# Units of seven products: sums of products made in PSUM, partial sums copied by ScalarE

## The chip, the cores and the metric

The kernel runs on one core of a Trainium2 chip. Its engines have a queue each and run side by side: TensorE (PE; its weight loads are shown as PEld), VectorE (DVE), ScalarE (ACT), GpSimd (POOL) and SyncE (SP, which issues the transfers of weights here). The metric is the device time of one execution in microseconds, the median of the runs shown.

## The reference

A decoder trunk of two layers over 512 tokens of width 1024. What the change touches is the feed-forward part, of which each layer has two (four in all), with width 2816:

```
def swiglu(h, w_gate, w_up, w_down):
    return (jax.nn.silu(h @ w_gate) * (h @ w_up)) @ w_down

for i in range(DEPTH):
    x = x + 0.5 * swiglu(rms_norm(x, ffn1_norm[i]), ffn1_w_gate[i], ffn1_w_up[i], ffn1_w_down[i])
    ...   # token mixing: attention, gating, pooling, one output projection
    x = x + 0.5 * swiglu(rms_norm(x, ffn2_norm[i]), ffn2_w_gate[i], ffn2_w_up[i], ffn2_w_down[i])
return rms_norm(x, final_norm)
```

## The kernel before

**Split operands.** Each float32 operand is split into a high part, which ScalarE makes with a copy that rounds, and a low part, the remainder, which VectorE makes with a subtraction. A product of two blocks is then three matmuls: high x high, high x low and low x high.

**Units.** The columns of `w_gate` and `w_up` are taken 256 at a time; a unit is one such piece, gate units and up units by turns, and two of them are a pair. An FFN has eleven pairs in three parts (`PART_PAIRS`), of three, four and four pairs; behind each part stands its share of the down projection in four steps `d`. The first part computes its units plainly (`columns`, matmuls of 512 columns). Parts two and three, called blocks below, have eight units each and compute every unit with seven products in place of eight (a Strassen-Winograd scheme, `unit7`): the input is cut into A11, A12, A22 and sums S1 to S4, the weights into B11, B21, B22 and sums T1 to T4. One `product` is 12 matmuls of 256 columns. Over four FFNs there are 64 such units in eight blocks.

**TensorE's stream in a unit, before.** P1 = A11 B11 into the third quarter of `side`, P2 = A12 B21 into the second quarter of `psum`, then S2 T2, S3 T3 and S1 T1 into the first, third and fourth quarters of `psum`, then A22 T4 and S4 B22 into the first two quarters of `side`. Each product has a quarter of its own, so TensorE waits in a unit only for weights (`part_made`, `split_made`) and, at its start, for the quarters of two units ago (`evacuated`, `side_evacuated`; `psum` and `side` have two buffers each).

**What VectorE does in a unit n, before**, in the order of its queue: the remainders of unit n+1's first weights (`lo_first`, two instructions); the addition of `p1_copy` to two products, which makes the first output block and `u2`; the rest of unit n+1's remainders (`lo_rest`); the addition of `u2` to two products (`u34`); the last quarter of the output; the remainder of a finished pair (`act_lo_part`); the weight sums of unit n+2 (`t_sums`, three instructions, which wait for that unit's load); the two middle quarters of the output; after an up unit the gating product. In the last unit of a block there is no unit n+1 in the block: `split_d(k, 0)`, the remainder of the first block of down weights, stands in place of `lo_first`.

**What ScalarE does in a unit n, before**: the silu of the last gate unit or the high part of the last pair; one copy of P1 to `p1_copy` (the only product that it copies); the high parts of unit n+1's last weights (`hi_rest`), or, in the last unit of a block, the high part of the first down weights (`split_d(k, 0)`, written to `hi_d`); the high parts of unit n+2 (`hi_b1`, `hi_t123`).

**Loads.** SyncE loads a unit's weights, 1 MB, into one of three buffers. From the fourth unit of a block on, the load of unit n waits until unit n-3 is done (`free7`), so it is issued at the start of unit n-2 and lands within it.

All queues run in program order, and an instruction that waits holds up what stands behind it on its engine.

Of the kernel before, what the change touches and what calls it, by code (L numbers as in the profile page):

```python
# [22 lines left out]
ALU = mybir.AluOpType  # L23
ACT = mybir.ActivationFunctionType

P = 128
# [49 lines left out]
def trunk(nc, x, ffn1_norm, ffn1_w_gate, ffn1_w_up, ffn1_w_down, mix_norm, w_in, b_gate, b_ln_g,  # L76
# [46 lines left out]
    with ExitStack() as ctx:  # L123
# [41 lines left out]
        u2, p1_copy = wide[:, 0:HALF], wide[:, HALF:2 * HALF]  # L165
        u34 = acc
# [130 lines left out]
        p1_copied = sem("p1_copied")  # L297
# [236 lines left out]
        def _(pe):  # L534
# [83 lines left out]
            def product(o, col, x, w_h, w_l):  # L618

                for k in range(KH):  # L620
                    b = slice((x * KH + k) * HALF, (x * KH + k + 1) * HALF)
                    for n, (l, r) in enumerate(((w_h, s_hi), (w_h, s_lo), (w_l, s_hi))):
                        mm = nc.tensor.matmul(o[:, col:col + HALF], l(k), r[:, b], start=k == 0 and n == 0,  # L623
                                              stop=k == KH - 1 and n == 2)
# [332 lines left out]
        def _(act):  # L957
# [72 lines left out]
            def ffn(layer, gain, last):  # L1030
# [55 lines left out]

                def up_hi(i):
                    counts["ev1"].next()
                    counts["se1"].next()
                    act.wait_ge(act_made, counts["act"].next())  # L1090
                    nc.scalar.activation(pair(act_hi, i), us[:, :], ACT.Copy).then_inc(act_hi_made, 1)
# [17 lines left out]
                for b, (p0, p1) in enumerate(PART_PAIRS):  # L1109
                    n0, k = PART_AT[b], 2 * (p1 - p0)  # L1110
                    if b > 0:
                        for n in range(n0, n0 + k):
                            m = counts["unit7"].now()
                            counts["unit7"].next()
                            if n == n0:

                                done(n - 1)
                                hi_b1(n + 1)
                                hi_t123(n + 1)
                            elif n % 2:  # L1120
# [14 lines left out]
                            if n < n0 + k - 2:  # L1135
                                act.wait_ge(product_done, 6 * m + 2)
# [3 lines left out]
                            counts["unit"].next()  # L1140
                        up_hi(p1 - p0 - 1)
# [78 lines left out]
            for layer in range(DEPTH):  # L1220
# [86 lines left out]
                counts["sd1"].next()  # L1307

# [92 lines left out]
        def _(dve):  # L1401
# [3 lines left out]
                                           "l0", "l1", "l2", "s_hi", "t", "acc_hi")}  # L1405
# [124 lines left out]
            def ffn(layer, own, gain, last):  # L1530
# [43 lines left out]
                def act_lo_part(i):  # L1574
                    dve.wait_ge(act_hi_made, counts["act_hi"].next())
                    nc.vector.tensor_tensor(pair(act_lo, i), us[:, :], pair(act_hi, i).bitcast(F32),
                                            ALU.subtract).then_inc(act_ready, 1)

                def inner(i):
# [17 lines left out]
                    nc.vector.tensor_tensor(us[:, :], us[:, :], gs[:, :], ALU.mult).then_inc(act_made, 1)  # L1597
                    act_lo_part(i)
                    behind_pair(i)

                def t_sums(n):
                    w_raw, w_lo_, t, t_lo, w = buffers7(n, s0)
# [7 lines left out]
                    dve.wait_ge(t_made, counts["t"].next())  # L1610
                    nc.vector.tensor_tensor(tile7(t, T4_), b[:, 1, :, 0, :], tile7(t, T2_), ALU.subtract).then_inc(t_made, 1)
# [29 lines left out]
                def two_halves(t):  # L1641
                    return t.rearrange("p (h t) -> p h t", h=2)

                def twice(t):
                    return t.unsqueeze(1).broadcast_to([P, 2, HALF])

                def unit7(b, n, n0, k, pending):
# [30 lines left out]
                for b, (p0, p1) in enumerate(PART_PAIRS):  # L1678
                    n0, k = PART_AT[b], 2 * (p1 - p0)
                    if b > 0:  # L1680
                        pending = None
                        for n in range(n0, n0 + k):
                            unit7(b, n, n0, k, pending)
                            pending = (n - n0) // 2 if n % 2 else None
                        act_lo_part(p1 - p0 - 1)
# [385 lines left out]
```

## Time and profile before

| | us |
|---|---|
| median of three runs | 2287.36 (2287.18 to 2287.74) |
| span of the profiled execution, first to last instruction | 2285.9 |
| median less that span | 1.46 |
| TensorE busy | 2275.0 |
| VectorE busy | 1529.1 |
| ScalarE busy | 849.6 |

The profiled execution was not timed apart from its span; the 1.46 us is the part of a run that lies around the span, if the profiled execution is taken to be a run like the others. Matmuls are pipelined and the ends of their records overlap the next ones, so distances are read from start to start. "Granted clock" is the share of TensorE's full 2.4 GHz that the chip let through.

### The profile page before, as it was taken

What the parts mean: (1) busy time and instruction counts of PE and PEld (TensorE: products, weight loads), DVE (VectorE), ACT (ScalarE), POOL (GpSimd) and SP (SyncE); (2) the same over time, 40 slices, a digit from 0 to 9 for tenths busy, and PEclk for the clock granted to TensorE, in tenths of its full rate; (3) what the DMA queues carried; (4) which work ended last, traced back from release to release, by engine and by line L of the source; (5) the groups of instructions that cost most, each with busy time, mean ns of one, the idle gap of its engine ahead of it and who ended that gap; (6) DMA issues with size and microseconds to landing.
All of it is one profiled execution on the core that took longest, in us unless ns stands there. A gap on an engine that the chain in (4) does not pass through costs nothing.

```text
span 2285.9 us, 31530 instructions
## 1 busy us (share of the span) xinstructions
PE 2275.0 (100%) x13549; PEld 1998.1 (87%) x13549; DVE 1529.1 (67%) x1721; ACT 849.6 (37%) x937; POOL 30.8 (1%) x70
## 2 busy tenths in 40 slices
PE   9999999999999999999999999999999999999998
PEld 7898998888888888989888989889888888899897
DVE  6895977455544568959668959665554355698694
ACT  5343433323522334424334434332244224344342
POOL 5000000000000000000000000000000000000000
PEclk9999999999999999999999999999999999999999
DMA  5324233322222423323223333332212333233232
GB/s 162 97 93 129 75 111 115 93 74 66 79 83 87 129 85 100 111 92 112 94 90 112 94 111 94 110 115 84 83 51 79 96 118 99 79 108 128 75 113 72
DMA packets 231393, 222.68 MB, mean 97 GB/s; under 512 B 4208, under 2 KB 229600, under 8 KB 231264
## 3 DMA queue, kind: packets, MB, share of 16 engines
q1 hardware_dynamic: 225744, 215.29, 30.0%
q10 hardware_dynamic: 5520, 5.51, 0.7%
q8 instruction: 100, 1.64, 0.3%
q14 instruction: 29, 0.24, 0.0%
HBM read 218.69 MB, written 2.10 MB: 97 GB/s over the span
## 4 chain that ended last, share of the span: by engine, by line
PE 99%; DVE 1%; ACT 0%; issue 0%; DVEq 0%; POOL 0%; POOLq 0%
PE psum L571 56%; PE psum L623 16%; PE side L623 12%; PE psum L837 6%; PE psum L771 2%; PE side L571 1%; PE psum L583 1%; PE side L894 1%; PE side L854 1%; PE side L874 0%; PE side L879 0%; PE side L781 0%; PE side L753 0%; PE side L862 0%; PE psum L698 0%; PE side L792 0%
## 5 line engine op out<-in xcount | busy, mean ns | idle before, releaser
L571 PE MATMUL psum<-h_hi,w_hi 128*128 128x512 f32 x944 | 369.5, 391 | 0.2 <-DVE wide L1446 0.2
L571 PE MATMUL psum<-h_hi,w_lo 128*128 128x512 f32 x944 | 367.4, 389 | 0.0
L571 PE MATMUL psum<-h_lo,w_hi 128*128 128x512 f32 x944 | 367.3, 389 | 0.0
L1424 DVE TENSOR_TENSOR w_lo<-raw,w_hi 128x2048 fp32r<-128x2048 f32 (+2 forms) x127 | 248.4, 1956 | 100.2 <-ACT w_hi L970 99.4
L970 ACT ACTIVATE w_hi<-raw 128x2048 fp32r<-128x2048 f32 (+2 forms) x127 | 208.6, 1642 | 246.9 <-PE psum L571 219.8
L623 PE MATMUL psum<-s_hi,hi 128*128 128x256 f32 x1024 | 289.8, 283 | 0.0
L623 PE MATMUL psum<-s_lo,hi 128*128 128x256 f32 x1024 | 289.8, 283 | 0.0
L571 PE MATMUL psum<-act_hi,w_lo 128*128 128x512 f32 x704 | 273.9, 389 | 0.0
L1068 ACT ACTIVATE hi<-t_sum 128x1536 fp32r<-128x1536 f32 (+1 forms) x128 | 134.2, 1055 | 264.7 <-DVE t_sum L1608 264.7
L571 PE MATMUL psum<-act_hi,w_hi 128*128 128x512 f32 x576 | 224.1, 389 | 0.0
L571 PE MATMUL psum<-act_lo,w_hi 128*128 128x512 f32 x576 | 224.1, 389 | 0.0
L623 PE MATMUL psum<-s_hi,t_lo 128*128 128x256 f32 x768 | 217.3, 283 | 0.0
L623 PE MATMUL side<-s_lo,hi 128*128 128x256 f32 x768 | 217.3, 283 | 0.0
L623 PE MATMUL side<-s_hi,hi 128*128 128x256 f32 x768 | 217.3, 283 | 0.0
L571 PEld LDWEIGHTS psum<-h_hi,w_hi 128*128 128x128 f32 x944 | 177.2, 188 | 37.8 <-issue 0.7
L571 PEld LDWEIGHTS psum<-h_lo,w_hi 128*128 128x128 f32 x944 | 177.2, 188 | 37.3 <-issue 0.7
L571 PEld LDWEIGHTS psum<-h_hi,w_lo 128*128 128x128 f32 x944 | 177.2, 188 | 36.8
L623 PEld LDWEIGHTS psum<-s_hi,hi 128*128 128x128 f32 x1024 | 196.6, 192 | 0.0
L623 PEld LDWEIGHTS psum<-s_lo,hi 128*128 128x128 f32 x1024 | 196.6, 192 | 0.0
L1489 DVE SCALAR_TENSOR_TENSOR xT<-psum,xT 128x1024 f32<-128x1024 f32 x53 | 64.9, 1224 | 139.6 <-PE psum L571 139.3
L571 PEld LDWEIGHTS psum<-act_hi,w_lo 128*128 128x128 f32 x704 | 132.1, 188 | 27.4
L623 PEld LDWEIGHTS side<-s_hi,hi 128*128 128x128 f32 x768 | 147.4, 192 | 0.3
(272 smaller groups left out, 4342.2 us busy)
## 6 DMA issues: line engine op xcount, KB each, us to landing
raw<-in_ffn_w_up_dram SPq DMA_DIRECT2D x44, 1024.0 KB, 5.4
raw<-in_ffn_w_gate_dram SPq DMA_DIRECT2D x43, 1024.0 KB, 5.4
raw<-in_w_in_dram SPq DMA_DIRECT2D x42, 1024.0 KB, 5.3
raw<-in_ffn_w_down_dram SPq DMA_DIRECT2D x32, 1024.0 KB, 5.2
raw<-in_ffn_w_down_dram SPq DMA_DIRECT2D x16, 768.0 KB, 4.5
raw<-in_w_in_dram SPq DMA_DIRECT2D x24, 512.0 KB, 4.2
raw<-in_w_out_dram SPq DMA_DIRECT2D x8, 1024.0 KB, 5.3
raw<-in_w_proj_b_dram SPq DMA_DIRECT2D x8, 512.0 KB, 3.5
```

What stands on the lines that cost most here:

```text
L571: mm = nc.tensor.matmul(dst[:, c * S:(c + 1) * S], l[:, a], r[:, b], start=first and k == ks[0] and n == 0, stop=last and k == ks[-1] and ...
L583: mm = nc.tensor.matmul(o, l[:, k * P:(k + 1) * P], r[:, k * S:(k + 1) * S], start=(k == 0 and n == 0), stop=(k == KD - 1 and n == 2))
L623: mm = nc.tensor.matmul(o[:, col:col + HALF], l(k), r[:, b], start=k == 0 and n == 0, stop=k == KH - 1 and n == 2)
L771: mm = nc.tensor.matmul(d, l[:, k * S + t * P:k * S + (t + 1) * P], r[:, b], start=(k == 0 and m == 0), stop=(k == KD - 1 and m == 2))
L837: mm = nc.tensor.matmul(psum[0][:, c * S:(c + 1) * S], l[:, k * UNIT_N + c * P:k * UNIT_N + (c + 1) * P], r[:, k * S:(k + 1) * S], start=( ...
L854: nc.tensor.matmul(outs[b][h * HQ:(h + 1) * HQ, col:col + k1 - k0], t[rows_of(b), q + h * HQ:q + (h + 1) * HQ], t[rows_of(b), k + k0:k + k ...
L894: mm = nc.tensor.matmul(side[1][rows_of(b), KEYS + q0:KEYS + q1], v[:, col:col + HEAD_DIM], pT[b][:, c0:c0 + q1 - q0], start=(m == 0), sto ...
L970: nc.scalar.activation(w_hi[s][:, 0:k * n], raw[s][:, 0:k * n], ACT.Copy).then_inc(hi_made, 1)
L1068: nc.scalar.activation(dst, src, ACT.Copy).then_inc(hi_made, 1)
L1424: nc.vector.tensor_tensor(w_lo[s][:, a], raw[s][:, a], w_hi[s][:, a].bitcast(F32), ALU.subtract).then_inc(split_made, 1)
L1489: i_ = nc.vector.scalar_tensor_tensor(x_, src, scale, x_, ALU.mult, ALU.add)
```

## The change

The seven products of a unit stay, with their matmuls, and so do all loads. They are put in another order, and TensorE adds products onto others that stand in PSUM. The order is now:

1. A11 B11 into the first quarter of `psum`
2. A12 B21 into the first quarter of `side`
3. S2 T2 added onto 1, after ScalarE has copied 1 to `p1_copy`
4. S1 T1 into the third quarter of `side`
5. S3 T3 added onto 1 + 3, after ScalarE has copied that sum to `u2`
6. S4 B22 added onto 4, after ScalarE has copied 4 to `p5_copy`
7. A22 T4 added onto 1 + 3 + 5, after VectorE has added `p5_copy` to that sum and written it as the last quarter of the output (`corner_made`)

VectorE loses two additions of 128x512 and keeps one of 128x256 (the corner) and one of 128x512 (`side_out`, two quarters of the output). The second quarter of the output is taken by ScalarE straight from `psum` in the next unit (`take_last`), through the silu for a gate unit. The silu of a gate unit is therefore made in three pieces. `t_sums` is cut in two: the first two sums stand ahead of the corner, the last behind it. The gating product moves to the start of the next unit. In the last unit of a block, ScalarE's `split_d(k, 0)` stands behind its three copies, and VectorE's stands ahead of the corner.

```
--- before.py
+++ after.py
...
 # TensorE, product(): start=not add and k == 0 and n == 0
+            def product(o, col, x, w_h, w_l, add=False):
...
 # TensorE, unit7()
                 pe.wait_ge(part_made, 3 * m + 1)
-                product(o2, 2 * HALF, A11_, w(B11_), b_lo(0, 0)).then_inc(product_done, 1)
-                product(o, HALF, A12_, w(B21_), b_lo(1, 0)).then_inc(product_done, 1)
+                product(o, 0, A11_, w(B11_), b_lo(0, 0)).then_inc(product_done, 1)
+                product(o2, 0, A12_, w(B21_), b_lo(1, 0)).then_inc(product_done, 1)
                 pe.wait_ge(part_made, 3 * m + 2)
-                product(o, 0, S2_, w(T2_), t_lo(T2_)).then_inc(product_done, 1)
-                product(o, 2 * HALF, S3_, w(T3_), t_lo(T3_)).then_inc(product_done, 1)
-                product(o, 3 * HALF, S1_, w(T1_), t_lo(T1_)).then_inc(product_done, 1)
+                pe.wait_ge(product_copied, 3 * m + 1)
+                product(o, 0, S2_, w(T2_), t_lo(T2_), add=True).then_inc(product_done, 1)
+                product(o2, 2 * HALF, S1_, w(T1_), t_lo(T1_)).then_inc(product_done, 1)
+                pe.wait_ge(product_copied, 3 * m + 2)
+                product(o, 0, S3_, w(T3_), t_lo(T3_), add=True).then_inc(product_done, 1)
+                unit()
+                pe.wait_ge(product_copied, 3 * m + 3)
+                product(o2, 2 * HALF, S4_, w(B22_), b_lo(1, 1), add=True).then_inc(product_done, 1)
                 pe.wait_ge(part_made, 3 * m + 3)
-                product(o2, 0, A22_, w(T4_), t_lo(T4_)).then_inc(product_done, 1)
-                unit()
-                product(o2, HALF, S4_, w(B22_), b_lo(1, 1)).then_inc(unit_done, 1)
+                pe.wait_ge(corner_made, m + 1)
+                product(o, 0, A22_, w(T4_), t_lo(T4_), add=True).then_inc(unit_done, 1)
...
 # ScalarE
+                def copy_product(to, from_, products):
+                    act.wait_ge(product_done, products)
+                    nc.scalar.activation(to, from_, ACT.Copy).then_inc(product_copied, 1)
+
+                def take_last(n):
+                    done(n)
+                    t, f = (us, ACT.Copy) if n % 2 else (gs, ACT.Silu)
+                    nc.scalar.activation(t[:, HALF:2 * HALF], psum[n % 2][:, 0:HALF], f).then_inc(evacuated[n % 2], 1)
...
                             if n == n0:
-
                                 done(n - 1)
                                 hi_b1(n + 1)
+                            else:
+                                take_last(n - 1)
+                                act.wait_ge(side_evacuated[1 - n % 2], counts[f"se{1 - n % 2}"].next())
+                                if n % 2:
+                                    silu_rest()
+                            copy_product(p1_copy, psum[n % 2][:, 0:HALF], 6 * m + 1)
+                            if n == n0:
                                 hi_t123(n + 1)
-                            elif n % 2:
-
-                                counts["ev0"].next()
-                                act.wait_ge(side_evacuated[0], counts["se0"].next())
-                                silu()
-                            else:
+                            elif n % 2 == 0:
                                 up_hi((n - n0) // 2 - 1)
-                            act.wait_ge(product_done, 6 * m + 1)
-                            nc.scalar.activation(p1_copy, side[n % 2][:, S:S + HALF], ACT.Copy).then_inc(p1_copied, 1)
+                            copy_product(u2, psum[n % 2][:, 0:HALF], 6 * m + 3)
+                            copy_product(p5_copy, side[n % 2][:, 2 * HALF:3 * HALF], 6 * m + 4)
                             if n < n0 + k - 1:
-                                if n > n0:
-                                    done(n - 1)
                                 hi_rest(n + 1)
                             else:
                                 split_d(k, 0)
...
 # VectorE, unit7()
+                    if pending is not None:
+                        times_gate()
                     if n < n0 + k - 1:
                         lo_first(n + 1)
                     else:
                         split_d(k, 0)
-                    dve.wait_ge(product_done, 6 * m + 3)
-                    dve.wait_ge(p1_copied, m + 1)
-                    chain(nc.vector.tensor_tensor(wide[:, :].rearrange("p (q t) -> p q t", t=HALF)[:, 0:3 + 4 * s:2 + 4 * s, :],
-                                                  two_halves(psum[s][:, 0:S]), twice(p1_copy), ALU.add))
+                    if n > n0:
+                        done()
+                    if n < n0 + k - 2:
+                        t_sums_first(n + 2)
+                    dve.wait_ge(product_done, 6 * m + 5)
+                    dve.wait_ge(product_copied, 3 * m + 3)
+                    dve.wait_ge(act_made, counts["act"].now())
+                    dve.wait_ge(act_ready, counts["act_lo"].now())
+                    nc.vector.tensor_tensor(dst[:, 3 * HALF:], psum[s][:, 0:HALF], p5_copy, ALU.add).then_inc(corner_made, 1)
+                    counts[f"ev{s}"].next()
+                    if n < n0 + k - 2:
+                        t_sum_last(n + 2)
                     if n < n0 + k - 1:
                         lo_rest(n + 1)
-                    dve.wait_ge(product_done, 6 * m + 5)
-                    chain(nc.vector.tensor_tensor(two_halves(u34[:, :]), two_halves(psum[s][:, S:2 * S]), twice(u2), ALU.add))
-                    evac(s, nc.vector.tensor_tensor(dst[:, 3 * HALF:], psum[s][:, 3 * HALF:], u34[:, 0:HALF], ALU.add))
+                    dve.wait_ge(product_done, 6 * m + 6)
+                    side_out(s, nc.vector.tensor_tensor(two_blocks(dst), two_blocks(side[s][:, :]), two_halves(wide[:, 0:S]), ALU.add))
                     if pending is not None:
                         act_lo_part(pending)
-                    if n < n0 + k - 2:
-                        t_sums(n + 2)
-                    done()
-                    v_ = side_out(s, nc.vector.tensor_tensor(dst[:, HALF:3 * HALF], side[s][:, 0:S], u34[:, :], ALU.add))
-                    if s == 1:
-                        dve.wait_ge(side_evacuated[1], v_)
-                        dve.wait_ge(silu_made, counts["silu"].next())
-                        nc.vector.tensor_tensor(us[:, :], us[:, :], gs[:, :], ALU.mult).then_inc(act_made, 1)
```

## Rows read from the trace of the kernel before

**Rows 1.** The page: busy us of each engine, share of the span, instructions.

```profile
PE 2275.0 (100%) x13549; PEld 1998.1 (87%) x13549; DVE 1529.1 (67%) x1721; ACT 849.6 (37%) x937; POOL 30.8 (1%) x70
```

**Rows 2.** Chain in order of time, first FFN: start us, us, what.

```profile
114.35 5.76 PE psum L623 x48
124.43 5.76 PE psum L623 x48
...
193.55 43.55 PE psum L571 x192
```

**Rows 3.** Instructions in order of time, before the units: TensorE waits for VectorE.

```profile
27.50 0.69 DVE L1769 TENSOR_TENSOR acc<-squares 128x512 f32<-128x512 f32 x1
...
28.24 1.12 PE L598 MATMUL side<-acc,ones 128*128 128x512 f32 x2 [1.26 <-DVE acc L1769]
```

**Rows 4.** Busy time by engine in the first block of units.

```profile
112.50:193.55 81.05, 81.05 (x675) 80.98 (x674) 73.92 (x88) 35.77 (x44) 0.00 (x0) 1.00 0.32 100
```

**Rows 5.** Instructions in order of time, TensorE: last unit's start, down projection's start.

```profile
183.31 0.28 PE L623 MATMUL side<-s_hi,hi 128*128 128x256 f32 x1
...
193.39 0.40 PE L571 MATMUL psum<-act_hi,hi_d 128*128 128x512 f32 x1
```

**Rows 6.** Instructions in order of time, VectorE, second unit of the block.

```profile
130.23 0.69 DVE L1663 TENSOR_TENSOR acc<-psum,wide 128x512 f32<-128x512 f32 x1 [0.86 <-PE psum L623]
130.95 0.42 DVE L1664 TENSOR_TENSOR wide<-psum,acc 128x256 f32<-128x256 f32 x1
131.30 1.22 DVE L1606 TENSOR_TENSOR t_sum<-raw 128x1024 f32<-128x1024 f32 x1
132.55 0.69 DVE L1608 TENSOR_TENSOR t_sum<-t_sum,raw 128x512 f32<-128x512 f32 x1
133.27 0.69 DVE L1611 TENSOR_TENSOR t_sum<-raw,t_sum 128x512 f32<-128x512 f32 x1
```

**Rows 7.** Instructions in order of time, ScalarE then VectorE, last unit.

```profile
184.71 1.06 ACT L1041 ACTIVATE wide<-wide 128x1024 f32<-128x1024 f32 x1 [5.15 <-DVE wide L1670]
185.68 0.37 ACT L1128 ACTIVATE wide<-side 128x256 f32<-128x256 f32 x1
185.94 1.91 ACT L1068 ACTIVATE hi_d<-raw 128x2048 fp32r<-128x2048 f32 x1
...
187.88 2.29 DVE L1636 TENSOR_TENSOR w_lo<-raw,hi_d 128x2048 fp32r<-128x2048 f32 x1 [3.20 <-ACT hi_d L1068]
190.09 0.68 DVE L1658 TENSOR_TENSOR wide<-psum,wide 128x512 f32<-128x512 f32 x1
...
193.59 0.69 DVE L1670 TENSOR_TENSOR wide<-side,acc 128x512 f32<-128x512 f32 x1 [1.63 <-PE side L623]
...
196.67 1.23 DVE L1576 TENSOR_TENSOR act_lo<-wide,act_hi 128x1024 fp32r<-128x1024 f32 x1 [1.13 <-ACT act_hi L1091]
```

**Rows 8.** In order of time: ScalarE behind a load; SyncE issuing a load.

```profile
138.56 1.06 ACT L1068 ACTIVATE hi<-raw 128x1024 fp32r<-128x1024 f32 x1 [0.21 <-DMA raw<-in_ffn_w_gate_dram]
...
143.18 0.37 SPq L389 DMA_DIRECT2D raw<-in_ffn_w_up_dram  x1
```

**Rows 9.** One load each, KB, us from issue to landing.

```profile
raw<-in_ffn_w_gate_dram SPq DMA_DIRECT2D x1, 1024.0 KB, 5.4
...
raw<-in_ffn_w_gate_dram SPq DMA_DIRECT2D x1, 1024.0 KB, 6.4
```

**Rows 10.** Instructions on the tile `hi_d`: min/median/max ns, first and last start.

```profile
L1068 ACT ACTIVATE hi_d<-raw x8: 1900/1900/1907, 185.9 to 2222.7; 128x2048 fp32r<-128x2048 f32 x8
```

**Rows 11.** Busy time at the kernel's end; then granted clock, DMA share, GB/s.

```profile
2278.00:2280.00 2.00, 0.20 (x2) 0.00 (x0) 2.00 (x3) 1.33 (x2) 0.00 (x0) 1.00 0.23 87
2280.00:2282.00 2.00, 0.00 (x0) 0.00 (x0) 1.21 (x2) 0.69 (x1) 0.00 (x0) 0.68 1.02 376
```

**Rows 12.** Instructions in order of time, VectorE's first split, two units apart.

```profile
135.86 1.22 DVE L1617 TENSOR_TENSOR raw_lo<-raw,hi 128x1024 fp32r<-128x1024 f32 x1
...
156.47 1.22 DVE L1617 TENSOR_TENSOR raw_lo<-raw,hi 128x1024 fp32r<-128x1024 f32 x1
```

More of the change, by code:

```diff
@@ L164, in trunk @@
         hi7_1 = [at(f"hi7_1{a}", (80 - 16 * a) * KB_, 7 * Q, F32R) for a in range(2)]
-        u2, p1_copy = wide[:, 0:HALF], wide[:, HALF:2 * HALF]
-        u34 = acc
+        p1_copy, u2, p5_copy = wide[:, 0:HALF], wide[:, HALF:2 * HALF], acc[:, 0:HALF]
         x_in = at("x_in", M, TILES * D)
@@ L296, in trunk @@
         t_made = sem("t_made")
-        p1_copied = sem("p1_copied")
+        product_copied = sem("product_copied")
+        corner_made = sem("corner_made")
         part_made = sem("part_made")
@@ L616, in open_ffn @@
                 columns(o, unit(), h_hi, h_lo, range(KD), True, True, need=need_h).then_inc(unit_done, 1)
-            def product(o, col, x, w_h, w_l):
+            def product(o, col, x, w_h, w_l, add=False):
                 for k in range(KH):
@@ L622, in product @@
                     for n, (l, r) in enumerate(((w_h, s_hi), (w_h, s_lo), (w_l, s_hi))):
-                        mm = nc.tensor.matmul(o[:, col:col + HALF], l(k), r[:, b], start=k == 0 and n == 0,
-                                              stop=k == KH - 1 and n == 2)
+                        mm = nc.tensor.matmul(o[:, col:col + HALF], l(k), r[:, b], start=not add and k == 0 and n == 0,
+                                              stop=k == KH - 1 and n == 2, skip_group_check=True)
                 return mm
@@ L1085, in hi_rest, with silu_rest @@
                     hi(tile7(w, B22_), blocks(w_raw)[:, 1, :, 1, :])
+                def copy_product(to, from_, products):
[5 more added lines that the diff above has]
+                    nc.scalar.activation(t[:, HALF:2 * HALF], psum[n % 2][:, 0:HALF], f).then_inc(evacuated[n % 2], 1)
+                    counts[f"ev{n % 2}"].next()
+                def silu_rest():
+                    nc.scalar.activation(gs[:, 0:HALF], gs[:, 0:HALF], ACT.Silu)
+                    nc.scalar.activation(gs[:, 2 * HALF:], gs[:, 2 * HALF:], ACT.Silu).then_inc(silu_made, 1)
                 def up_hi(i):
-                    counts["ev1"].next()
-                    counts["se1"].next()
                     act.wait_ge(act_made, counts["act"].next())
@@ L1135, in ffn @@
                             if n < n0 + k - 2:
-                                act.wait_ge(product_done, 6 * m + 2)
                                 hi_b1(n + 2)
@@ L1140, in ffn @@
                             counts["unit"].next()
+                        take_last(n0 + k - 1)
+                        counts["se1"].next()
                         up_hi(p1 - p0 - 1)
@@ L1307, in _ @@
                 counts["sd1"].next()
+                counts["se1"].next(4)
                 def head_hi(n):
@@ L1404, in _ @@
                                            "head", "gate", "merged", "pooled", "y", "half", "scored_b", "unit7",
-                                           "l0", "l1", "l2", "s_hi", "t", "acc_hi")}
+                                           "l0", "l1", "l2", "s_hi", "t", "acc_hi", "act", "act_lo")}
             counts |= {k: Count(1) for k in ("ev0", "ev1", "se0", "se1")}
@@ L1577, in act_lo_part @@
                                             ALU.subtract).then_inc(act_ready, 1)
+                    counts["act_lo"].next()
                 def inner(i):
@@ L1597, in inner @@
                     nc.vector.tensor_tensor(us[:, :], us[:, :], gs[:, :], ALU.mult).then_inc(act_made, 1)
+                    counts["act"].next()
                     act_lo_part(i)
@@ L1601, in t_sums, with t_sums_first @@
                 def t_sums(n):
+                    t_sums_first(n)
+                    t_sum_last(n)
+                def t_sums_first(n):
                     w_raw, w_lo_, t, t_lo, w = buffers7(n, s0)
@@ L1610, in t_sums, with t_sum_last @@
                     dve.wait_ge(t_made, counts["t"].next())
+                def t_sum_last(n):
+                    w_raw, w_lo_, t, t_lo, w = buffers7(n, s0)
+                    b = blocks(w_raw)
                     nc.vector.tensor_tensor(tile7(t, T4_), b[:, 1, :, 0, :], tile7(t, T2_), ALU.subtract).then_inc(t_made, 1)
@@ L1639, in split_d, with two_blocks, times_gate, unit7 @@
                         counts["l0"].next(16)
[L1641 to L1647, printed above, removed]
+                def two_blocks(t):
+                    return t.rearrange("p (q t) -> p q t", t=HALF)[:, 0:3:2, :]
+                def times_gate():
+                    dve.wait_ge(evacuated[1], counts["ev1"].now())
+                    dve.wait_ge(side_evacuated[1], counts["se1"].now())
+                    dve.wait_ge(silu_made, counts["silu"].next())
+                    nc.vector.tensor_tensor(us[:, :], us[:, :], gs[:, :], ALU.mult).then_inc(act_made, 1)
+                    counts["act"].next()
+                def unit7(n, n0, k, pending):
                     s = n % 2
@@ L1655, in unit7, with two_halves @@
                         split_d(k, 0)
-                    dve.wait_ge(product_done, 6 * m + 3)
-                    dve.wait_ge(p1_copied, m + 1)
-                    chain(nc.vector.tensor_tensor(wide[:, :].rearrange("p (q t) -> p q t", t=HALF)[:, 0:3 + 4 * s:2 + 4 * s, :],
-                                                  two_halves(psum[s][:, 0:S]), twice(p1_copy), ALU.add))
+                    if n > n0:
[10 more added lines that the diff above has]
+                        t_sum_last(n + 2)
                     if n < n0 + k - 1:
                         lo_rest(n + 1)
-                    dve.wait_ge(product_done, 6 * m + 5)
-                    chain(nc.vector.tensor_tensor(two_halves(u34[:, :]), two_halves(psum[s][:, S:2 * S]), twice(u2), ALU.add))
-                    evac(s, nc.vector.tensor_tensor(dst[:, 3 * HALF:], psum[s][:, 3 * HALF:], u34[:, 0:HALF], ALU.add))
+                    dve.wait_ge(product_done, 6 * m + 6)
+                    side_out(s, nc.vector.tensor_tensor(two_blocks(dst), two_blocks(side[s][:, :]), two_halves(wide[:, 0:S]), ALU.add))
                     if pending is not None:
                         act_lo_part(pending)
-                    if n < n0 + k - 2:
-                        t_sums(n + 2)
-                    done()
-                    v_ = side_out(s, nc.vector.tensor_tensor(dst[:, HALF:3 * HALF], side[s][:, 0:S], u34[:, :], ALU.add))
-                    if s == 1:
-                        dve.wait_ge(side_evacuated[1], v_)
-                        dve.wait_ge(silu_made, counts["silu"].next())
-                        nc.vector.tensor_tensor(us[:, :], us[:, :], gs[:, :], ALU.mult).then_inc(act_made, 1)
+                def two_halves(t):
+                    return t.rearrange("p (h t) -> p h t", h=2)
                 for i in range(PART_PAIRS[0][1]):
@@ L1682, in ffn @@
                         for n in range(n0, n0 + k):
-                            unit7(b, n, n0, k, pending)
+                            unit7(n, n0, k, pending)
                             pending = (n - n0) // 2 if n % 2 else None
+                        done()
+                        times_gate()
                         act_lo_part(p1 - p0 - 1)
```

## The prediction

> **What bounds the kernel now.** I read the page first: TensorE is busy for 2275.0 of 2285.9 us, the others far less [rows 1]. A busy TensorE need not be a full one, so the next view is the chain in order of time [rows 2]: stretches of 5.76 us, 48 matmuls of the products, begin at 114.35 and 124.43, exactly 10.08 us apart. A unit has 7 products of 12 matmuls, so 84 x 0.12 us = 10.08 us: nothing is left between units. The block's eight units end at 193.55 and the down projection goes on at once. There are 64 such units (two blocks of eight, four FFNs), 645 us of the span, in which TensorE waits for nothing. The list of waits names three of its matmuls that waited for another engine, 3.2 us together, all ahead of the first unit; one of them, 1.26 us, is in [rows 3].
>
> So the change cannot gain in its own place unless the 0.12 us falls, and it removes no matmul. It can only lose, where a new wait of TensorE ends late. The other engines matter only through that. In the eight units of a block VectorE is busy 73.92 of 81.05 us and ScalarE 35.77 us [rows 4].
>
> **A clock for one unit.** I count t from the first matmul of a unit (183.31 in the last unit of the first block; the next block of work starts at 193.39, 10.08 later [rows 5]). Product k starts at 1.44(k-1). Its semaphore is seen 0.20 later than its nominal end: the unit that starts at 193.39 - 7 x 10.08 = 122.83 has its fifth product end at 130.03, and VectorE, idle for it, starts at 130.23 [rows 6]; at the block's end it is 193.59 against 193.39 [rows 5, 7]. From a ScalarE end to a VectorE start takes 0.03 us (185.94 + 1.91 = 187.85, then 187.88) [rows 7], from a VectorE end to a TensorE start 0.05 us (28.19, then 28.24) [rows 3].
>
> **What goes and what comes.** VectorE loses two 128x512 additions per unit, 0.68 and 0.69 us [rows 6, 7], 1.37 x 64 = 88 us of its busy time. They lie beside TensorE's full stream: 0 us of the time. ScalarE gets two more copies of a 128x256 product and the block "take last", each about the 0.37 us of the copy that it makes now (the next instruction starts 0.26 later) [rows 7]. The silu of 1.06 us is cut in three. About 1.2 us per unit on an engine at 44%: 0 us, as long as its order lets each copy be made in time. The matmul count, shapes and reads of TensorE stay; partial sums that stand in PSUM already take the same instruction as eleven of the twelve matmuls of every product now. Priced 0; no row shows a 0.12 us that depends on the destination.
>
> **The four new waits of TensorE in an ordinary unit.**
> *First copy*: product 1 is seen at 1.64, copied by 2.01, released at 2.06 (taking 0.05 for this engine too); product 3 wants it at 2.88. *Second*: seen 4.52, released 4.94, wanted 5.76. *Third*: seen 5.96, released 6.38, wanted 7.20. Each has 0.82 us to spare, which ScalarE may be late. Before the first it has "take last" at 0.20 and, in odd units, the rest of the silu after VectorE's last addition of the unit before (which ends at about 0.6 by the order below; the rest of the silu is less than a whole one's 0.97, so it is through by 1.57, before 1.64). Between first and second it has the 1.06 us split of a pair or less. Behind the third stand the weight splits: ScalarE's 35.77 / 8 = 4.47 us a unit [rows 4] less the copy's 0.26 and the silu's 0.97 (184.71 to 185.68 to 185.94 [rows 7]; in other units a pair's split of the same size) is 3.24 us, from 6.22 to 9.5, before the next unit's first work at 10.28. Cost 0.
>
> *Corner*: product 7 (wanted at 8.64) waits for VectorE's 0.42 us addition [rows 6], and in VectorE's order the first weight sums of unit n+2 stand ahead of it. These need a weight load that is issued 0.19 after the unit's start (142.99, issue 143.18) and is seen at about 5.65 (ScalarE waited for it until 138.56 in the unit of 132.91) [rows 8]. Then 1.25 and 0.72 us (131.30 to 132.55 to 133.27) [rows 6], the corner at 7.62, release at 7.62 + 0.42 + 0.05 = 8.09: 0.55 us to spare. Before the load is in, VectorE has the gating product, two splits (1.22 us [rows 12], and one half as wide again, about 1.8 us by that row), 4.3 us from 0.6 on, so it is through by 4.9. Five units of a block hang on such a load, 40 in all. Their landings read 5.2 to 5.6 us except for one of 5.8, two of 6.3 and one of 6.4 [rows 9]; 5.8 still fits, the other three cost about 0.35, 0.35 and 0.45 us. Sum 1.1 us.
>
> **The last unit of a block.** There is no unit n+1, so in that place both engines split the first block of down weights, and here the order has turned. Before, ScalarE started this split behind the first copy, 185.94 (t = 2.63), and VectorE, idle 3.20 us for it, had it done by 190.09 [rows 7], ahead of any need. After, ScalarE makes the split behind the *third* copy, and VectorE's half of it stands *ahead* of the corner addition, on which TensorE now waits. By rows 7:
> - product 4 seen at 5.96, copy, split starts at 6.22, takes 1.91 (1.90 median of the eight [rows 10]): 8.13
> - VectorE starts at 8.16; its next instruction 2.21 later (187.88 to 190.09): corner at 10.37
> - corner 0.42, release 0.05: product 7 starts at 10.84 instead of 8.64.
>
> TensorE stands still for 2.20 us, with nothing queued that it could take instead: its stream is in order, and behind product 7 stands the down projection. Eight times (the same tile is split eight times [rows 10]): 17.6 us. Bounds of one stall: 1.9 us if releases cost nothing and the corner follows at the shorter steps, 2.5 us if the split starts 0.3 us later. What is late next: product 7 ends 2.2 us later, and the work on the last pair follows it as before: its remainder, the last of that chain, now ends at 196.67 + 1.23 = 197.90, 4.5 us into the down projection [rows 7], which needs that pair only after 36 of its matmuls, 8.2 us at 43.55 / 192 = 0.227 us [rows 2]. No second stall. The time is not given back, since all that comes after is TensorE's own full stream.
>
> **The clock during the stall.** The profile's tail shows an idle TensorE: last work at 2278.2, and the granted clock still 1.00 (2.4 GHz) in the slice to 2280, 0.68 in the next, a mean over a fall towards its lower level (1.2 GHz) [rows 11]. A 2.2 us stop between full streams is about as long as what that row leaves untouched, so I price it 0. The Trainium skill ("TensorE: Matmul & The Clock Gate", part 1 on the HAM clock gate) says that an idle array is taken back to half rate and has to earn the full one again; by that rule each stall would cost more than its own length, and the tail agrees that the fall exists, not that 2 us bring it on. Its case is among the rivals.
>
> **Sum.** 17.6 + 1.1 = 18.7 us on the profiled span of 2285.9, 2304.6; the runs' median 2287.36 lies 1.46 us above that span, which I carry over: 2306.1 us, 0.8% slower.
>
> **Rivals.**
> *More late corners.* If loads land about 0.95 us later than they do now, 40 units lose 0.4 us each: 16 + 17.6, so 2321 us. For it: only 0.55 us to spare. Against: issues are tied to the same event, and 36 of 40 landings read 5.2 to 5.6.
> *The clock falls after each stall.* Product 7 and some of the down projection would run at half rate. From 1.44 us (product 7 alone at 0.24 a matmul) to 12.3 us (with the first 48 down matmuls, 48 x 0.227 = 10.9 us, at double) in each of eight places, on top of 18.7: 2318 to 2404 us. Against: rows 11.
> *No stall.* If the split is done earlier than I read it, or something covers it, only late landings remain: 2288.5 us, the same. The orders of both engines are plain in the code, so little speaks for it.
> *Faster: VectorE is the hidden bound.* Its first split recurs at 135.86 and 156.47, 20.61 us for a pair against TensorE's 20.16 [rows 12]: it falls back 0.45 us a pair, 1.8 us a block. Were TensorE paying that at the end of each block, freeing 2.74 us a pair would return up to 8 x 1.8 = 14 us: 2273 us. It decides only if TensorE's pause at the block's end is over the 2.2 us that I add there; the rows show none (193.39, on the 0.12 grid) [rows 5].
>
> **How the numbers follow.** Forecast 0.80, late corners 0.08, clock 0.03, no stall 0.05, faster 0.04. The forecast's own range is 8 x 1.9 to 8 x 2.5 with 0 to 2 us of late landings: 2302.5 to 2309.4. The range reaches a little below, to 2302, and up to 2312 into the late corners. A measurement of this kernel tells about 0.2% (4.6 us) from no change: faster 0.04, same 0.05, slower 0.91.
>
> **What would show it.** In the profile after: unit starts 10.08 us apart inside a block; eight TensorE waits of about 2.2 us before the twelve matmuls of the last product of a block, put down to the corner addition; VectorE's split of hi_d ending some 0.1 us ahead of that addition and starting 3.6 us later in its unit than now; VectorE about 88 us less busy, ScalarE up to 80 us more; granted clock 1.00 throughout. I am wrong if these eight waits are missing, if ordinary units are longer than 10.08, or if the clock falls.

## The result

The changed kernel takes 2309.65 us (median of four executions, 2307.17 to 2312.75) against 2287.27 us, a ratio of 1.0099 (95% interval 1.0085 to 1.0113): 1% slower, 22.4 us. Forecast were 2306.1 us and a range of 2302 to 2312. The profiled execution took 2307.17 us, with a span of 2305.4 us, 19.5 us more than that of before.

The page: busy time first, the answer to [rows 1].

```profile
span 2305.4 us, 31794 instructions
...
PE 2276.4 (99%) x13549; PEld 1997.7 (87%) x13549; DVE 1442.0 (63%) x1593; ACT 915.6 (40%) x1161; POOL 30.7 (1%) x70
```

TensorE has the same 13549 matmuls and nearly the same busy time. VectorE is 87 us less busy (88 forecast), ScalarE 66 us more. None of the 87 us is seen in the time.

Where the time went stands in the list of waits, TensorE's matmuls only (us in total, times, longest):

```profile
PE psum L623 <- DVE wide L1699: 17.6, 9, 2.2
PE psum L702 <- POOL ident L487: 1.7, 1, 1.7
PE side L696 <- DMA x_in<-in_x_dram: 1.0, 2, 0.6
```

Two more lines of under 1 us stand below, ahead of the units as these two. Only the first line is new: nine waits for L1699, the corner addition, none for a copy of ScalarE. The chain in order of time shows an ordinary unit and the last unit of the first block (start us, us, what), where [rows 2] had an unbroken stream:

```profile
170.22 1.44 PE side L623 x12
171.66 2.88 PE psum L623 x24
174.54 1.44 PE side L623 x12
...
180.30 1.44 PE side L623 x12
...
187.50 1.46 PE side L623 x12
188.98 0.02 ACT acc L1094
189.00 0.26 issue
189.26 1.91 ACT hi_d L1072
...
191.35 2.05 issue
193.40 0.43 DVE wide L1699
193.83 0.14 issue
193.97 1.66 PE psum L623 x12
195.63 43.55 PE psum L571 x192
```

Products of 1.44 us follow each other without a gap to 187.50; sixth products recur at 170.22 and 180.30, 10.08 us apart, so an ordinary unit has its old length. Then the chain leaves TensorE: the fourth product's end, ScalarE's third copy, its split of `hi_d`, VectorE's half of that split, the corner, and only then product 7. The instructions of VectorE and TensorE there, to be held against [rows 5, 7]:

```profile
191.19 2.29 DVE L1665 TENSOR_TENSOR w_lo<-raw,hi_d 128x2048 fp32r<-128x2048 f32 x1 [7.45 <-ACT hi_d L1072]
193.40 0.42 DVE L1699 TENSOR_TENSOR wide<-psum,acc 128x256 f32<-128x256 f32 x1
```

```profile
183.02 0.28 PE L623 MATMUL psum<-s_hi,hi 128*128 128x256 f32 x1
...
191.54 0.28 PE L623 MATMUL side<-s_hi,raw_lo 128*128 128x256 f32 x1
193.97 0.36 PE L623 MATMUL psum<-s_hi,hi 128*128 128x256 f32 x1 [2.15 <-DVE wide L1699]
194.16 0.28 PE L623 MATMUL psum<-s_lo,hi 128*128 128x256 f32 x1
...
195.46 0.40 PE L571 MATMUL psum<-act_hi,hi_d 128*128 128x512 f32 x1
```

The unit starts at 183.02, the down projection at 195.46: 12.44 us in place of 10.08. Eight times 2.36 us is 18.9 us. The ninth wait is a corner in an ordinary unit, 0.42 us and 0.21 us of restart, behind a load that came late. Together they are the 19.5 us of the profiled execution. The other three executions took 2309.21, 2310.09 and 2312.75 us, with a mean granted clock of 0.998, 0.998 and 0.997; all executions of the kernel before that stand beside the experiments have 0.999. That part is what the experiments had to settle.

### The profile page after: what moved, and what is told of

It is laid out like the page before. It is cut to its first block, busy times and chain, and to the rows that moved or that the text cites. A ratio compares the mean times of both kernels' runs of the same rounds, so it can differ in the third digit from the quotient of the medians.

```text
span 2305.4 us, 31794 instructions
## 1 busy us (share of the span) xinstructions
PE 2276.4 (99%) x13549; PEld 1997.7 (87%) x13549; DVE 1442.0 (63%) x1593; ACT 915.6 (40%) x1161; POOL 30.7 (1%) x70
## 4 chain that ended last, share of the span: by engine, by line
PE 96%; ACT 1%; issue 1%; DVE 1%; DMA 1%; DVEq 0%; ACTq 0%
PE psum L571 56%; PE psum L623 15%; PE side L623 11%; PE psum L841 6%; PE psum L775 2%; PE side L571 1%; PE psum L583 1%; PE side L898 1%; ACT hi_d L1072 1%; PE side L858 1%; PE side L883 0%; PE side L878 0%; PE side L785 0%; PE side L757 0%; DMA raw<-in_ffn_w_up_dram 0%
## 5 line engine op out<-in xcount | busy, mean ns | idle before, releaser
L623 PE MATMUL psum<-s_hi,hi 128*128 128x256 f32 x1024 | 290.4, 284 | 17.7 <-DVE wide L1699 17.6
```

## The experiments

Three theories. **Order**: the loss is the turned order in the last unit of a block, and nothing else in the change costs time. **Clock**: what varies above it is the granted clock, which falls after some of the stalls. **Late corner**: what varies is loads that hold the corner in ordinary units. Two rivals to all of them: units that are slower as such, and a gain from VectorE's free time. "Before" in this section is the kernel before, run on the same chip (2287.2 to 2287.3 us).

### Split back behind the first copy

```
+                            if n == n0 + k - 1:
+                                split_d(k, 0)
                             copy_product(u2, psum[n % 2][:, 0:HALF], 6 * m + 3)
                             copy_product(p5_copy, side[n % 2][:, 2 * HALF:3 * HALF], 6 * m + 4)
                             if n < n0 + k - 1:
                                 hi_rest(n + 1)
-                            else:
-                                split_d(k, 0)
```

> The changed kernel, but in the last unit of a block ScalarE splits the first down weights behind its first copy, where it stood before the change, in place of behind the third. ORDER theory (the loss is the turned order in the last unit): the split is through at 3.8 of the unit, VectorE's half at 6.1, the corner is not held, and the eight stretches from the last unit's start to the down projection fall from 12.44 back to 10.08 us: 18.9 us return. What the changed kernel lost above that, some 3 us in the median: by the CLOCK theory (the granted clock falls after some of the stalls in some executions) it goes with the stalls, 2287.3 to 2288.5 us; by the LATE CORNER theory (loads that land late hold the corner in ordinary units) it stays, 2290 to 2291 us. RIVAL (the units as such are slower, by summing in PSUM or by more waits): 2300 us or more. RIVAL (VectorE's free time is worth something): under 2286 us.

Measured: 2287.56 us (eleven executions), ratio to before 1.0003 (0.9994 to 1.0012), granted clock 0.999 in all. TensorE's waits:

```profile
PE psum L702 <- POOL ident L487: 1.7, 1, 1.7
PE side L598 <- DVE acc L1808: 1.1, 1, 1.1
PE psum L571 <- DVE wide L1465: 0.2, 1, 0.2
```

That is the whole list. ScalarE in the last unit:

```profile
184.89 1.90 ACT L1072 ACTIVATE hi_d<-raw 128x2048 fp32r<-128x2048 f32 x1
187.49 0.38 ACT L1094 ACTIVATE wide<-psum 128x256 f32<-128x256 f32 x1 [0.70 <-PE psum L623]
```

The split fits between the first and the second copy, which still waits 0.70 us for its product. All waits for the corner are gone and so is the whole loss, with everything else of the change in place: the new order of products, the sums in PSUM, ScalarE's copies, VectorE's lighter load. The order theory holds; units slower as such and a gain from VectorE's free time both fall. For late corners in the executions that were not traced 0.36 us are left at the most likely, 2.7 us by the interval's end; the traced one has none.

### Corner first, split second

```
                         lo_first(n + 1)
-                    else:
-                        split_d(k, 0)
...
                         lo_rest(n + 1)
+                    else:
+                        split_d(k, 0)
```

> The changed kernel, but in the last unit of a block VectorE makes the corner ahead of its half of the split of the first down weights; ScalarE's split stays behind the third copy. ORDER theory: the last product is not held; VectorE's half ends at 10.45 of the unit, and the down projection, wanted at 10.08, starts about 0.5 us late (0.37 and 0.15 for the restart): 8 x 0.5 = 4 us over before, 2291 to 2292 us, no fall of the granted clock. RIVAL (ScalarE's late split is the cause by itself, wherever VectorE's half stands): as the changed kernel, 2307 us or more.

Measured: 2292.35 us, just above the 2291 to 2292 expected, ratio 1.0022 (1.0013 to 1.0032), clock 0.999 in all executions. The start of the down projection, in a unit that began at 182.99:

```profile
192.95 0.28 PE L623 MATMUL psum<-s_hi,t_lo 128*128 128x256 f32 x1
193.56 0.47 PE L571 MATMUL psum<-act_hi,hi_d 128*128 128x512 f32 x1 [0.33 <-issue]
193.87 0.39 PE L571 MATMUL psum<-act_lo,hi_d 128*128 128x512 f32 x1
```

With the 0.12 us grid it was wanted at 193.07. It starts at 10.57, 0.49 us late, and its first matmul takes 0.31 us to the next in place of 0.23: 0.57 x 8 = 4.6 us of the 5.2. The profile names no releaser for this wait; VectorE goes on from its half to its next instruction at 193.38, 0.18 us ahead of TensorE's start, so by the times the wait is for that half. ScalarE's split is as late as in the changed kernel, and most of the loss is gone: what cost the time was that TensorE's last product stood behind VectorE's half of it.

### The same lateness in the kernel before

```
                                 hi_rest(n + 1)
                             else:
+                                act.wait_ge(product_done, 6 * m + 4)
                                 split_d(k, 0)
```

> The kernel before the change, but in the last unit of a block ScalarE waits for the unit's fourth product before it splits the first down weights, as late as the changed kernel does. ORDER theory: the lateness alone is nearly free where no product waits for VectorE behind that split; VectorE's half is through at 10.4 of the unit, and only the down projection, wanted at 10.08, starts about 0.5 us late: 8 x 0.5 = 4 us, 2291 to 2292 us. RIVAL (the late split costs 18 us in any order): 2305 us or more.

Measured: 2289.71 us, ratio 1.0010 (1.0001 to 1.0020), 2.4 us or 0.3 us a block. ScalarE's split and the start of the down projection, in a unit that began at 182.72:

```profile
188.68 1.91 ACT L1068 ACTIVATE hi_d<-raw 128x2048 fp32r<-128x2048 f32 x1 [3.25 <-PE psum L623]
193.02 0.47 PE L571 MATMUL psum<-act_hi,hi_d 128*128 128x512 f32 x1
```

It is less than the 4 us expected because no copy stands behind the fourth product in this kernel, so ScalarE's split starts at 5.96 of the unit in place of 6.24. The down projection starts at 10.30, 0.22 us late, and its first matmul takes 0.08 us longer than the next ones. A late split is nearly free where no product of the unit waits behind it. The loss needs both halves of the turn.

### Split between the second and the third copy

```
                             copy_product(u2, psum[n % 2][:, 0:HALF], 6 * m + 3)
+                            if n == n0 + k - 1:
+                                split_d(k, 0)
                             copy_product(p5_copy, side[n % 2][:, 2 * HALF:3 * HALF], 6 * m + 4)
                             if n < n0 + k - 1:
                                 hi_rest(n + 1)
-                            else:
-                                split_d(k, 0)
```

> The changed kernel, but in the last unit of a block ScalarE splits the first down weights between its second and its third copy. ORDER theory: the split runs from 4.78 to 6.68 of the unit, the third copy is released at about 7.15 (wanted at 7.20), VectorE's half is through at 8.92 and the corner at 9.34, so the last product starts near 9.5 to 9.65 in place of 8.64: 0.9 to 1.0 us in each of eight places, 7 to 8 us, 2294.5 to 2295.5 us. CLOCK theory: a stop of 0.9 us leaves the granted clock alone, 0.999 in every execution. RIVAL (any split ahead of the corner costs the whole): as the changed kernel.

Measured: 2296.23 us, above the 2294.5 to 2295.5 expected, ratio 1.0038 (1.0025 to 1.0050), clock 0.999 in all six executions. Product 7 of the last unit:

```profile
192.37 0.28 PE L623 MATMUL side<-s_hi,raw_lo 128*128 128x256 f32 x1
193.36 0.35 PE L623 MATMUL psum<-s_hi,hi 128*128 128x256 f32 x1 [0.72 <-DVE wide L1699]
193.56 0.28 PE L623 MATMUL psum<-s_lo,hi 128*128 128x256 f32 x1
```

0.99 us from matmul to matmul in place of 0.12, and 0.20 for the next: 0.95 us in each place, 7.6 of the 8.9 us. A ninth wait, 0.18 us, is a late corner, and this execution begins its first unit 0.55 us later than the kernel before (113.30 against 112.75); the rest is open. With 0, 0.95 and 2.36 us a block the loss goes by the length of the stop, and stops of 1 us left the clock alone.

### A longer stall

```
                     a = slice(0, k * UNIT_N)
+                    if d == 0:
+                        chain(nc.vector.tensor_tensor(lo[:, a], raw[r][:, a], w[:, a].bitcast(F32), ALU.subtract))
                     nc.vector.tensor_tensor(lo[:, a], (raw7 if d == 1 else raw[r])[:, a], w[:, a].bitcast(F32),
```

> The changed kernel, but VectorE makes its half of the split of the first down weights twice, ahead of the corner, so TensorE stands still about 2.2 to 2.3 us longer in each of eight places. ORDER theory alone: each stall 4.6 us, 8 x 2.25 = 18 us more than the changed kernel, 2327 to 2329 us. CLOCK theory: TensorE idle for 4.6 us in one piece is longer than what the tail of the trace of before left untouched, so the granted clock falls in most places and the last product and part of the down projection run at 1.2 GHz: at least 1.4 us in each place on top, 2339 us or more, mean granted clock under 0.995. If the clock stays at 0.999 the clock has no part in it.

Measured: 2339.26 us, ratio 1.0229 (1.0214 to 1.0245), clock 0.991 or 0.992 in every execution. The waits, and busy time by stretch around the first stall (us; busy PE, PEld, DVE, ACT, POOL; granted clock, DMA share, GB/s):

```profile
PE psum L623 <- DVE wide L1701: 35.8, 8, 4.5
```

```profile
194.00:196.00 2.00, 0.17 (x1) 0.20 (x2) 2.00 (x3) 0.00 (x0) 0.00 (x0) 0.97 0.00 0
196.00:198.00 2.00, 2.00 (x10) 2.00 (x11) 0.28 (x1) 0.00 (x0) 0.00 (x0) 0.50 0.69 221
198.00:200.00 2.00, 2.00 (x9) 1.71 (x8) 0.81 (x1) 0.38 (x1) 0.00 (x0) 0.67 0.92 320
```

Waits grew by 35.8 - 17.6 = 18.2 us, but the time by 32 us over the execution of the changed kernel whose clock was 0.999. The rest, 14 us, is the clock: it stands at 0.50 (1.2 GHz) in the slice behind the start of product 7 (195.83), and is on its way back in the slice to 200. From the restart to the end of the down projection, six of the eight places lose 1.3 to 1.6 us by it and the other two 2.5 and 2.8 us, 14.2 us together. The clock theory holds for a stall of this length.

### The changed kernel once more

> The changed kernel once more, with more executions. Each execution's mean granted clock stands beside its time. CLOCK theory: executions at 0.999 take about 2307 us, and the later ones are later by what the clock lost (0.001 of 2300 us at the granted clock is 2.3 us), up to 2313 us at 0.997; if the trace holds such an execution, one or two of the eight last products run at 1.2 GHz. LATE CORNER theory: the times spread at an even clock, with more and longer waits of TensorE for the corner in ordinary units.

Measured: 2313.32 us, ratio 1.0114 (1.0097 to 1.0131). All eight executions of the changed kernel, both occasions:

```
granted clock   us
0.999           2307.17
0.998           2309.21  2310.09  2311.32
0.997           2312.75  2312.93
0.996           2313.70
0.995           2316.27
```

The profiled one is that of 0.996. Its stall is the known one, and then the matmuls stretch in mid-product:

```profile
194.40 0.36 PE L623 MATMUL psum<-s_hi,hi 128*128 128x256 f32 x1 [2.15 <-DVE wide L1699]
...
195.06 0.30 PE L623 MATMUL psum<-s_hi,t_lo 128*128 128x256 f32 x1
195.18 0.40 PE L623 MATMUL psum<-s_hi,hi 128*128 128x256 f32 x1
195.38 0.42 PE L623 MATMUL psum<-s_lo,hi 128*128 128x256 f32 x1
```

Steps of 0.12 us become 0.20 us at 195.18 (0.21 in the next), 0.8 us after TensorE went on. Four microseconds behind the first two of the eight stalls, busy time and granted clock:

```profile
194.40:198.40 4.00, 4.00 (x17) 3.61 (x18) 1.67 (x2) 0.38 (x1) 0.00 (x0) 0.60 0.85 276
322.50:326.50 4.00, 3.98 (x23) 3.58 (x24) 1.70 (x2) 0.93 (x2) 0.00 (x0) 1.00 0.81 273
```

Behind the third, fourth and seventh it fell too (0.57 to 0.61), behind the other three it stayed at 1.00. The fall does not always come in mid-product: behind the third stall the first matmul already runs at half rate, behind the fourth and the seventh the rate falls 0.9 and 0.5 us after the restart. The third, and the chain's line for the down projection behind the first:

```profile
983.66 0.55 PE L623 MATMUL psum<-s_hi,hi 128*128 128x256 f32 x1 [2.15 <-DVE wide L1699]
```

```profile
196.65 44.54 PE psum L571 x192
```

From the restart at 194.40 to the end of these 192 matmuls it is 46.79 us; in the execution without a fall, 193.97 to 195.63 + 43.55, it is 45.21. The fall cost 1.58 us, the other three 1.55 to 1.57 us, together 6.3 of the 6.6 us between the spans (2312.0 and 2305.4). TensorE's waits are 17.7 us in nine places, as before. So the spread of the changed kernel is the clock's and not that of late corners.

### Loads one product later

```
                             free7[n][0](free7[n][1])
+                            if 13 <= n < 18 or n >= 25:
+                                sp.wait_ge(product_done, 6 * (16 * load_ffn.calls + n - 2 - (10 if b == 1 else 14)) + 1)
                             load7(src, index7(n))
```

`load_ffn.calls` counts the FFNs done; the split stands behind the first copy.

> The run with the early split, but each of the 40 loads that land within a block's units is issued one product later (1.45 us: behind product 1 of unit n-2). LATE CORNER arithmetic: loads are seen at 7.1 of the unit instead of 5.65, the corner ends at 9.5 and the last product starts at about 9.65 to 9.7 in place of 8.64: 1.0 to 1.1 us in 40 units, 40 to 44 us over the run with the early split, 2328 to 2332 us, with waits of TensorE for the corner in 40 units. If the corner has more room than the 0.55 us that the prediction gave it, less; if loads do not hold it, 2287.5 us.

Measured: 2340.37 us, above the 2328 to 2332 expected, ratio 1.0232 (1.0215 to 1.0250), 52.8 us over the run with the early split. The wait that grew:

```profile
PE psum L628 <- DVE wide L1704: 39.7, 40, 2.4
```

Forty waits in forty units, as the arithmetic of the slack says. Thirty-five of them are 0.65 to 1.20 us long, the other five 1.88 to 2.41 us, and behind three of these five (2.05, 2.26 and 2.41 us) the granted clock fell. One of them, with busy time and clock behind it:

```profile
1427.99 0.51 PE L628 MATMUL psum<-s_hi,hi 128*128 128x256 f32 x1 [2.26 <-DVE wide L1704]
```

```profile
1428.00:1430.00 2.00, 2.00 (x9) 2.00 (x10) 1.97 (x4) 0.97 (x1) 0.00 (x0) 0.51 0.00 0
```

The waits' 39.7 us, 40 restarts of 0.21 us (2.36 less the 2.15 of a stall's wait, in the changed kernel) and three falls at about 1.6 us are 53 us: the whole of it. The falls stand in ordinary units here, so they come with the stop and not with the last unit of a block. The corner has no more room than about half a microsecond.

### First weight sums behind the corner

This one also has the early split.

```
-                    if n < n0 + k - 2:
-                        t_sums_first(n + 2)
                     dve.wait_ge(product_done, 6 * m + 5)
...
                     if n < n0 + k - 2:
+                        t_sums_first(n + 2)
                         t_sum_last(n + 2)
```

> As the run with the early split, and VectorE's first weight sums of unit n+2, which wait for a load, stand behind the corner instead of ahead of it, so no load can hold the corner. LATE CORNER theory: 1 to 3 us less than the run with the early split, 2287.3 us. If late corners cost nothing that can be measured, the two are equal within 0.5 us. RIVAL (ScalarE's splits, now made later, hold the first copy of the next unit): slower than the run with the early split, with waits of TensorE on ScalarE's copies.

Measured: 2309.25 us, ratio 1.0096 (1.0080 to 1.0111), clock 0.999. The rival came true. TensorE's wait, then ScalarE in an odd unit, where the first copy is the last line:

```profile
PE psum L623 <- ACT wide L1094: 15.5, 24, 0.7
```

```profile
122.09 1.49 ACT L1072 ACTIVATE hi<-t_sum 128x1536 fp32r<-128x1536 f32 x1 [1.45 <-DVE t_sum L1633]
123.49 0.36 ACT L1100 ACTIVATE wide<-psum 128x256 f32<-128x256 f32 x1
124.69 0.42 ACT L1104 ACTIVATE wide<-wide 128x256 f32<-128x256 f32 x1 [0.83 <-DVE wide L1705]
125.01 0.61 ACT L1105 ACTIVATE wide<-wide 128x512 f32<-128x512 f32 x1
125.53 0.36 ACT L1094 ACTIVATE wide<-psum 128x256 f32<-128x256 f32 x1
```

VectorE's last addition of a unit (L1705) now comes 1.8 us later, the rest of the silu waits for it, the first copy waits behind the silu in ScalarE's queue, and the third product waits for that copy, 24 times 0.65 us and a restart. VectorE's order in this kernel is bound on both sides: the corner within 0.55 us of a load, the first copy of odd units by the last addition.

No run is faster than the kernel before.

## Why the prediction held, step by step

- **What bounds the kernel.** Right. Units stay at 10.08 us; 87 us less on VectorE bought nothing, in the changed kernel or, with the stall removed, in the run with the early split (2287.56 against 2287.2).
- **The three copies.** Right: no wait of TensorE for ScalarE in the profile after. Their room is what the prediction said, and it can be used up (first weight sums behind the corner).
- **The corner in ordinary units.** Right in place, small in size: 1.1 us for three late loads were priced, one load was late enough in the profiled execution, 0.42 us and a restart. The 0.55 us of room is confirmed by the later loads.
- **The last unit.** The mechanism is the forecast one, in all its steps: split behind the third copy (189.26, 6.24 of the unit; 6.22 forecast), VectorE's half to 193.40 (10.38; 10.37 forecast), corner, product 7. The stall was under-sized: TensorE starts 0.15 us behind the corner's end and not 0.05, and its first matmul takes 0.19 us to the next and not 0.12. That makes 2.36 us in place of 2.20, 18.9 in place of 17.6. One sign was misread: the record of VectorE's half does not end 0.1 us ahead of the corner but overlaps its start by 0.08 us (191.19 + 2.29 against 193.40), as it overlapped the next instruction in [rows 7].
- **The clock.** The step "so I price it 0" is the one that failed in part. It rested on the tail of [rows 11], where one pause of about that length left the clock alone. One such pause is no proof for eight, and TensorE does not go on behind it, while here the clock fell up to 0.9 us after TensorE had gone on. The clock rival had a chance of 0.03 and a price of at least 1.44 us in all eight places; in fact a fall costs about 1.6 us and came in none and in four of the eight places in the two traced executions. "I am wrong ... if the clock falls" was a sign that the prediction set itself: by the mean granted clock (0.998 or less) it came true in seven of the eight executions. The Trainium skill ("TensorE: Matmul & The Clock Gate", part 1 on the HAM clock gate) says that an idle array goes back to half rate. The runs agree that it can: the full rate was lost behind all eight stops of 4.75 us, behind four of the sixteen traced stops of 2.43 us, and behind none of 0.99 us.
- **The sum.** 18.7 us were forecast. The execution without a fall has 19.5 (18.9 and a late corner), the median of four 22.4, and the four later ones 26.0, above the range of 2302 to 2312 that the forecast gave: what is missing there is the clock. That the first four have their median inside the range is in part luck: three of them lost something to the clock too, only less.

## What to carry to other kernels

When an edit makes the bound engine wait for another one in the middle of its work, walk that engine's queue in the special iterations, first and last, too: here 56 units of 64 had room for every new wait, and one long instruction that stood ahead of the awaited one in the other eight cost nearly all of the 1%. Relief of an engine that is not the bound was worth nothing here; check first whether the bound engine has a gap to fill. Price a stop of TensorE by its length and, where it is as long as the 2.4 us here, by the clock that it may lose behind it.

## What the runs showed of the hardware

- A stop of TensorE for 2.4 us from matmul to matmul (0.12 us of it normal) was followed by a fall of the granted clock from 2.4 to 1.2 GHz in 0 and in 4 of 8 places in two profiled executions of one kernel. The fall came between the restart itself and 0.9 us behind it, so product 7 can begin at full rate and end at half. With stops of 4.75 us the clock fell in all eight places, in five of them by the time that TensorE went on; with 0.99 us all six executions kept 0.999. In the ordinary units of the run with later loads, stops of 2.33, 2.53 and 2.69 us were followed by a fall, stops of 2.17 and 2.22 us were not. What decides between the places at 2.4 us stays open.
- A fall cost 1.55 to 1.58 us each behind the stalls of the changed kernel, and 1.3 to 2.8 us behind the longer ones.
- TensorE's restart behind a semaphore costs more than the release: 0.15 us from the end of the corner to the first matmul, then 0.07 us on that matmul, about 0.16 us more in all than the 0.05 us that the prediction took from its one row. Against the wait that the profile lists, a stop costs 0.21 us more (2.36 against 2.15).
